# Pooling layer of a two-layer decoder trunk: rows normalised in place, windows in another order, products staggered; one division moved in the attention stage

## The edit

In `mix_prompt` the division of the previous tile's attention output is issued ahead of the fourth slot's first bias instead of behind its second. In `pool_mix` the norm writes its rows into the sequences of all eight channel tiles, which now have a tile each, ScalarE copies the buffer rows there, the tile `h_pool` is gone, TensorE forms the norm's sums first, windows come in the order 16, 8, 4, 2, and products, additions to x and sums of squares of a pair of channel tiles stand behind the windows of the next pair. The last rows for the output are gathered by ScalarE into a tile of their own.

```diff
@@ -1057,6 +1057,8 @@
                 u = SLOTS * c + f
                 if (c, 2 * f + 1) in nth_level:
                     scale_level(nth_level[c, 2 * f + 1])
+                if c and f == 3:
+                    normalise_att(c - 1)
                 if u + 1 < len(steps):
                     bias(u + 1, 0)
                 if (c, 2 * f) in nth_product:
@@ -1065,8 +1067,6 @@
                     bias(u + 1, 1)
                 if c and f == 1:
                     update_state(c - 1)
-                if c and f == 3:
-                    normalise_att(c - 1)
                 following = (c, 2 * f + 2) if f < 3 else (c + 1, 0)
                 if following in nth_level:
                     if f == 3:
@@ -2701,26 +2701,32 @@
 
 
     io, ps = k.io, k.ps
-    hT = k.sb(ctx, "h_pool", [P, KD, R])
     SEG = POOL_BUF + TD
     HEAD = POOL_BUF + SEQ
     LEN = HEAD + BD * SEG
     BUF = BD * POOL_BUF
     OUT = POOL_BUF + NS
+    order = [d for g in range(len(WINDOWS) - 1, -1, -1) for d in (2 * g, 2 * g + 1)]
     z = k.sb(ctx, "z", [P, KD, R])
-    ext = k.sb(ctx, "ext", [P, 2, LEN])
+    ext = k.sb(ctx, "ext", [P, KD, LEN])
     sums = k.sb(ctx, "sums", [P, 2, LEN])
     inv = k.sb(ctx, "inv_count", [P, len(WINDOWS), 16])
     w = k.sb(ctx, "pool_w", [P, len(WINDOWS), 2, 2 * P])
     buf = k.sb(ctx, "buf_rows", [BUF, D])
-    bufT = k.sb(ctx, "bufT", [P, KD, BUF])
+    lastT = k.sb(ctx, "last_turned", [P, KD, OUT])
     last = k.sb(ctx, "last_rows", [OUT, D])
     fix = k.sb(ctx, "first_means", [P, 16])
-    w_landed, buf_landed, out_stored = k.sems(ctx, "w_landed", "buf_landed", "out_stored")
-    turned, copied, last_turned, last_copied, z_made, multiplied, added = k.sems(
-        ctx, "turned", "copied", "last_turned", "last_copied", "z_made", "multiplied", "added")
-    norm = SummedNorm(k, ctx, hT, k.mix_w[1], square=z[:, 0:2, :], total=k.total[:])
-    squared, prefetched = k.sems(ctx, "pool_squared", "prefetched")
+    buf_landed, w_landed, out_stored = k.sems(ctx, "buf_landed", "w_landed", "out_stored")
+    turned, copied, gathered, last_turned, last_copied, z_made, multiplied, added, x_squared = k.sems(
+        ctx, "turned", "copied", "gathered", "last_turned", "last_copied", "z_made", "multiplied", "added", "x_squared")
+    norm = SummedNorm(k, ctx, None, k.mix_w[1], square=z[:, 0:2, :], total=k.total[:])
+    (prefetched,) = k.sems(ctx, "prefetched")
+
+    def prompt(d):
+        return ext[:, d, POOL_BUF:HEAD]
+
+    def segments(d):
+        return ext[:, d, HEAD:LEN].rearrange("p (b r) -> p b r", r=SEG)
 
     @block.sync
     def _(sp):
@@ -2739,22 +2745,22 @@
 
     @block.tensor
     def _(pe):
+        norm.tensor(pe)
         pe.wait_ge(buf_landed, 16)
         for d in range(KD):
             m = pe.transpose(ps[:, 4 + d // 4, (d % 4) * P:(d % 4) * P + BUF], buf[:, d * P:(d + 1) * P], k.ident[0:BUF, 0:BUF])
         m.then_inc(turned, 1)
-        norm.tensor(pe)
-        pe.wait_ge(norm.normed, KD)
+        pe.wait_ge(gathered, 1)
         for d in range(KD):
-            m = pe.transpose(ps[0:OUT, 6 + d // 4, (d % 4) * P:(d % 4 + 1) * P], hT[:, d, R - OUT:R], k.ident[:])
+            m = pe.transpose(ps[0:OUT, 6 + d // 4, (d % 4) * P:(d % 4 + 1) * P], lastT[:, d, :], k.ident[:])
         m.then_inc(last_turned, 1)
         pe.wait_ge(w_landed, 32)
         pe.wait_ge(copied, 1)
-        for d in range(KD):
-            b = 3 * (d % 2)
-            pe.wait_ge(z_made, 2 * (d // 2 + 1))
-            if d >= 2:
-                pe.wait_ge(added, d - 1)
+        for n, d in enumerate(order):
+            b = 3 * (n % 2)
+            pe.wait_ge(z_made, 2 * (n // 2 + 1))
+            if n >= 2:
+                pe.wait_ge(added, n - 1)
             for i in range(2):
                 for g in range(G):
                     m = pe.matmul(ps[:, b + g, 0:GC], w[:, d // 2, i, (d % 2) * P:(d % 2 + 1) * P],
@@ -2763,57 +2769,85 @@
 
     @block.scalar
     def _(act):
+        norm.scalar(act)
         act.wait_ge(turned, 1)
-        act.copy(bufT[:], ps[:, 4:6, :].rearrange("p b (d n) -> p (b d) n", n=P)[:, :, 0:BUF]).then_inc(copied, 1)
-        norm.scalar(act)
+        seg = ext[:, :, HEAD:LEN].rearrange("p d (b r) -> p d b r", r=SEG)
+        for half in range(2):
+            src = ps[:, 4 + half, :].rearrange("p (d n) -> p d n", n=P)[:, :, 0:BUF].rearrange("p d (b r) -> p d b r", r=POOL_BUF)
+            for d in range(4):
+                x = act.copy(seg[:, 4 * half + d, :, 0:POOL_BUF], src[:, d])
+        x.then_inc(copied, 1)
+        act.wait_ge(norm.normed, 2 * KD)
+        act.copy(lastT[:, :, 0:POOL_BUF], ext[:, :, HEAD - POOL_BUF:HEAD])
+        for d in range(KD):
+            x = act.copy(lastT[:, d, POOL_BUF:OUT].rearrange("p (b t) -> p b t", t=TD), segments(d)[:, :, POOL_BUF:SEG])
+        x.then_inc(gathered, 1)
         act.wait_ge(last_turned, 1)
         act.copy(last[:].rearrange("p (b n) -> p b n", b=2), ps[0:OUT, 6:8, :]).then_inc(last_copied, 1)
-        act.wait_ge(multiplied, KD)
-        for d in range(KD):
-            act.wait_ge(added, d + 1)
-            act.activation(z[:, d, :] if d else k.total[:], k.xT[:, d, :], ACT.Square).then_inc(squared, 1)
+        for n, d in enumerate(order):
+            act.wait_ge(added, n + 1)
+            if n % 2 == 0:
+                act.wait_ge(multiplied, n + 2)
+            act.activation(z[:, d, :] if n else k.total[:], k.xT[:, d, :], ACT.Square).then_inc(x_squared, 1)
 
     @block.vector
     def _(dve):
-        norm.vector(dve)
-        dve.memset(ext[:, :, 0:POOL_BUF], 0.0)
-        dve.memset(sums[:], 0.0)
-        dve.wait_ge(copied, 1)
-        dve.wait_ge(w_landed, 32)
-        dve.drain()
-        for d in range(KD):
-            e = ext[:, d % 2, :]
-            wi = d // 2
-            seg = e[:, HEAD:LEN].rearrange("p (b r) -> p b r", r=SEG)
-            dve.tensor_copy(e[:, POOL_BUF:HEAD], hT[:, d, 0:SEQ])
-            dve.tensor_copy(seg[:, :, 0:POOL_BUF], bufT[:, d, :].rearrange("p (b r) -> p b r", r=POOL_BUF))
-            dve.tensor_copy(seg[:, :, POOL_BUF:SEG], hT[:, d, SEQ:R].rearrange("p (b t) -> p b t", t=TD))
-            dve.drain()
+        def window(n):
+            d = order[n]
+            wi, e, seg = d // 2, ext[:, d, :], segments(d)
             src, reach = e, 1
-            for n in range(wi + 1):
-
-                dst = sums[:, n % 2, :]
+            for i in range(wi + 1):
+
+                dst = sums[:, i % 2, :]
                 dve.tensor_tensor(dst[:, reach:LEN], src[:, reach:LEN], src[:, 0:LEN - reach], ALU.add)
                 dve.drain()
                 src, reach = dst, 2 * reach
             zp, zs = z[:, d, 0:SEQ], z[:, d, SEQ:R].rearrange("p (b t) -> p b t", t=TD)
-            dve.scalar_tensor_tensor(zp, src[:, POOL_BUF:HEAD], 1.0 / reach, e[:, POOL_BUF:HEAD], ALU.mult, ALU.subtract)
+            dve.tensor_tensor(fix[:], src[:, POOL_BUF:POOL_BUF + 16], inv[:, wi, :], ALU.mult)
             sseg = src[:, HEAD:LEN].rearrange("p (b r) -> p b r", r=SEG)
             dve.scalar_tensor_tensor(zs, sseg[:, :, POOL_BUF:SEG], 1.0 / reach, seg[:, :, POOL_BUF:SEG], ALU.mult, ALU.subtract)
-
-            dve.tensor_tensor(fix[:], src[:, POOL_BUF:POOL_BUF + 16], inv[:, wi, :], ALU.mult)
+            dve.scalar_tensor_tensor(zp[:, 16:SEQ], src[:, POOL_BUF + 16:HEAD], 1.0 / reach, e[:, POOL_BUF + 16:HEAD], ALU.mult, ALU.subtract)
             dve.drain()
             dve.tensor_tensor(zp[:, 0:16], fix[:], e[:, POOL_BUF:POOL_BUF + 16], ALU.subtract).then_inc(z_made, 1)
             dve.drain()
-        for d in range(KD):
-            dve.wait_ge(multiplied, d + 1)
+
+        def add(n):
+            d = order[n]
+            dve.wait_ge(multiplied, n + 1)
             x = grouped(k.xT[:, d, :])
-            dve.scalar_tensor_tensor(x, bank_cols(ps, 3 * (d % 2)), k.pool_s[:, d:d + 1], x, ALU.mult, ALU.add).then_inc(added, 1)
-        dve.wait_ge(squared, 1)
-        for d in range(1, KD):
-            dve.wait_ge(squared, d + 1)
-            dve.tensor_tensor(k.total[:], k.total[:], z[:, d, :], ALU.add)
-            dve.drain()
+            dve.scalar_tensor_tensor(x, bank_cols(ps, 3 * (n % 2)), k.pool_s[:, d:d + 1], x, ALU.mult, ALU.add).then_inc(added, 1)
+
+        def sum_square(n):
+            dve.wait_ge(x_squared, n + 1)
+            if n:
+                dve.tensor_tensor(k.total[:], k.total[:], z[:, order[n], :], ALU.add)
+                dve.drain()
+
+        dve.memset(ext[:, :, 0:POOL_BUF], 0.0)
+        dve.memset(sums[:, :, 0:POOL_BUF], 0.0)
+        norm.sum_up(dve)
+        for d in order:
+            dve.scalar_tensor_tensor(prompt(d), k.xT[:, d, 0:SEQ], norm.weight[:, d:d + 1], k.total[:, 0:SEQ],
+                                     ALU.mult, ALU.mult).then_inc(norm.normed, 1)
+            dve.scalar_tensor_tensor(segments(d)[:, :, POOL_BUF:SEG], k.xT[:, d, SEQ:R].rearrange("p (b t) -> p b t", t=TD),
```

(18 more changed lines are left out.)

## What the kernel has to compute

```python
POOL_WINDOWS = (2, 4, 8, 16)            # one per group of 256 channels
POOL_BUF = 15
# layer 1
h = rmsnorm(x, mix_norm[1])
ext = concatenate([prev, h], axis=1)    # prev: the last 15 normalised rows of each sample
mean = (sum of the last `window` rows of ext) / min(rows so far, window)
z = mean - h                            # per group of 256 channels
y = (z @ w_pool[group]) * scale         # 256 x 256 per group
x = x + y
buf = ext[:, -15:]                      # an output
# layer 0, attention of a query
p = softmax(lg)                         # lg: scaled q.k over the selected keys
att = p @ v
```

## The kernel as it stood

| | before |
|---|---|
| time, median of 3 runs | 3216.59 us |
| span of the profiled execution | 3214.9 us |
| PE busy | 2944.9 us (92%) |
| DVE busy | 1730.0 us (54%) |
| ACT busy | 790.2 us (25%) |
| POOL busy | 476.5 us (15%) |
| first issue of the pooling stage, first issue of the next stage | 2162.26, 2280.17 us |

### One profiled run, no edit

How to read it: one execution, slowest core, us unless ns; L and a number is a source line. 1 busy time by engine, 2 the same in 40 slices (tenths; PEclk the granted TensorE clock), 3 DMA queues, 4 the chain that set the end, 5 groups by cost and what they waited for, 6 DMA issues and landing times. The chain is left out here.

```text
span 3214.9 us, 41921 instructions
## 1 busy us (share of the span) xinstructions
PE 2944.9 (92%) x17340; PEld 2519.7 (78%) x17340; DVE 1730.0 (54%) x2107; ACT 790.2 (25%) x1124; POOL 476.5 (15%) x486
## 2 busy tenths in 40 slices
PE   7999999898788788999999999882799999999998
PEld 6754444563566488999999999881699999999988
DVE  4699969965666544343333434638533343433553
ACT  3213431350455223111111111410311111111222
POOL 3242345646432030000000000000000000000000
PEclk9999999999899889999999999996899999999999
DMA  6501110657210231111111110110111111111011
GB/s 202 157 14 55 55 42 21 186 166 234 79 50 27 59 117 46 53 40 53 40 53 40 40 53 24 49 41 29 45 44 50 40 53 40 47 46 53 17 50 69
DMA packets 157723, 207.42 MB, mean 65 GB/s; under 512 B 14582, under 2 KB 118686, under 8 KB 157517
## 3 DMA queue, kind: packets, MB, share of 16 engines
q1 hardware_dynamic: 142549, 154.17, 15.0%
q0 software_dynamic: 14976, 50.35, 5.2%
HBM read 182.00 MB, written 22.71 MB: 64 GB/s over the span
## 5 line engine op out<-in xcount | busy, mean ns | idle before, releaser
L2103 PE MATMUL ps<-h_split,w_split 128*128 128x352 f32 x7488 | 1217.2, 324 | 17.7 <-DVE w_split L2573 8.2
L2103 PEld LDWEIGHTS ps<-h_split,w_split 128*128 128x128 f32 x7488 | 1207.8, 189 | 24.6 <-issue 12.4
L2103 PE MATMUL ps<-hidden,w_split 128*128 128x352 f32 x3456 | 566.3, 323 | 0.0
L2103 PEld LDWEIGHTS ps<-hidden,w_split 128*128 128x128 f32 x3456 | 558.1, 188 | 0.0
L2611 DVE TENSOR_TENSOR xT<-xT,ps 128x1056 f32<-128x1056 f32 x176 | 220.5, 1253 | 203.1 <-PE ps L2103 202.9
L374 PE MATMUL ps<-w_chunk,hT 128*128 128x512 f32 (+1 forms) x720 | 318.4, 596 | 0.0
L374 PEld LDWEIGHTS ps<-w_chunk,hT 128*128 128x128 f32 (+1 forms) x720 | 126.9, 181 | 171.3 <-issue 166.8
L2590 DVE TENSOR_TENSOR hT<-hT,ps 128x1056 f32<-128x1056 f32 x44 | 55.0, 1254 | 362.0 <-PE ps L2103 362.0
L2464 ACT CAST w_split<-hT 128x2048 fp32r<-128x2048 f32 (+1 forms) x82 | 145.3, 1772 | 388.2 <-PE ps L2103 388.2
L2573 DVE TENSOR_TENSOR w_split<-hT,w_split 128x2048 fp32r<-128x2048 f32 (+1 forms) x82 | 175.0, 2134 | 80.5 <-ACT w_split L2464 79.3
L2600 DVE TENSOR_TENSOR hT<-hT,ps 128x1056 f32<-128x1056 f32 x44 | 55.2, 1254 | 234.0 <-PE ps L2103 234.0
(11 more groups left out here) (356 smaller groups left out, 3246.5 us busy)
## 6 DMA issues: line engine op xcount, KB each, us to landing
hT<-in_w_up SPq DMA_DIRECT2D x44, 1024.0 KB, 5.2
hT<-in_w_down SPq DMA_DIRECT2D x22, 1024.0 KB, 4.9
w_chunk<-in_w_in SPq DMA_DIRECT2D x5, 2048.0 KB, 8.7
hT<-in_w_ple_gate SPq DMA_DIRECT2D x16, 512.0 KB, 3.9
xT<-in_x_prompt SPq DMA_DIRECT2D x8, 512.0 KB, 4.7
w_gate_tile<-in_w_in SPq DMA_DIRECT2D x8, 512.0 KB, 5.2
w_out_raw<-in_w_out SPq DMA_DIRECT2D x8, 512.0 KB, 4.3
x_rows<-in_x_prompt SPq DMA_DIRECT2D x16, 256.0 KB, 2.7
```

Source lines behind the costliest of these rows:

```text
L2103: m = pe.matmul(out, w[a], x[b][:, g * GC:(g + 1) * GC], start=first and i == 0, stop=last and i == 2)
```

## Expected

Both places were taken as bound by order, not by a full engine. Pooling 7.5 + 7.9 - 0.8 + 2 + 13, about 30 us, and attention 14 us less: 3172 us, 8 times in 10 between 3158 and 3188.

## Measured

Change in run time: -1.6%.

The kernel went from 3216.18 us (median of 4 runs beside it) to 3165.67 us (3164.31 to 3166.48, 4 runs): ratio 0.9837, 95% interval 0.9824 to 0.9851, 50.5 us less. The prediction was 3172 us with a range of 3158 to 3188.

The account below looks back on a forecast made before the run.

Parts of the forecast that it names:

- The front of the pooling stage: Pooling stage ahead of VectorE's reciprocals: issuing the statistic first puts transfer and turning beside the norm, 7.5 us less.
- Rows written straight into the sequences: Pooling stage: normalising in place removes one 0.69 us copy and two short ones per channel tile, 7.9 us over eight.
- memset less split norm: Pooling stage: the large memset in front goes, about 2 us, while the split norm adds about 0.8 us.
- the forecast's opening: Both places the change touches, in the pooling and attention stages, are bound by order, not by a full engine.
- The stagger: Pooling stage: six of eight products and additions lie between windows, so the 36.6 us behind the windows becomes 24, 13 less.
- Longest first brings little: Pooling stage: ordering windows longest first itself brings little but a short last window; no size given.
- The division ahead of the biases: Attention stage: ready when TensorE arrives, the division delays the biases by its own 0.7 us; 14 of 24.7 us waiting saved.
- The way to a slower kernel: Later biases stall scores, ScalarE squares hold VectorE at every pair, next-stage weights land late: 3225 us; slower by over 0.2%: 0.02.

## Review

### Why the prediction was right in direction and range, and where a term was too small

The change removed 50.5 us (3216.18 to 3165.67 us, ratio 0.9837, interval 0.9824 to 0.9851). The main cause is the pooling stage, which fell from 117.9 to 87.2 us because VectorE, which carries it almost alone, no longer waits for TensorE at six of its eight additions to x behind all its other work, nor for a transfer ahead of the norm, nor copies rows that could be written in place. VectorE's waiting in the stage fell by 22.0 us and its work by 8.7. The second cause is the division in the attention stage, which fell from 261.0 to 239.1 us. The forecast counted 30 us for the first and 14 for the second; 30.7 and 21.9 were measured, and some 2 us were lost elsewhere, in code that did not change.

- **The front of the pooling stage: 7.5 us forecast, 7.47 measured.** The reciprocals began 9.66 us behind the stage's first issue and now begin 2.19 us behind it. With the buffer rows alone turned (transposed by TensorE) first again the stage took 6.1 us more. Of the remaining 1.3 us, 1.1 come, by the traces, from ScalarE, whose table load of 1.28 us now lies in its wait instead of behind the copy of the buffer rows. The prediction put the whole 7.5 us down to the transfer and the turning and gave no working for the size, so that the number came out this near is in part luck.
- **Rows written straight into the sequences: 7.9 us forecast for the copies, 8.04 measured in the windows; 1.2 us for memset less split norm, 1.47 measured.** No run put the copies back; this part is read from the trace, where they are gone. It is work removed from VectorE and not order, so the forecast's opening, that the stage is bound by order alone, holds for the larger part only. The additions of the windows themselves are untouched: 1190 elements take 1.40 us before and after. The Trainium skill (VectorE: DVE Perf Modes, the section on the TRN2 errata) gives (N + 151)/0.96 ns for an addition of two fp32 tensors of N elements per partition; the estimate from it for 1190 elements is 1397 ns, and the trace, with a median of 1399 ns in the kernel before, agrees.
- **The stagger: 13 us forecast, 13.7 measured.** Additions to x and sums of squares took 36.6 us behind the windows and now take 22.9 us, with waits of 1.23, 0.23 and 2.23 us left. With the stagger alone undone the stage took 100.4 us, 13.2 us more, and VectorE again waited for TensorE ahead of six additions, 15.5 us in all.
- **"Longest first brings little": it brings 2.2 us.** The prediction saw only a short last window in it. With the shortest windows first the stage took 89.4 us. The last pair's products then follow 10.88 us of idle TensorE, run at a granted clock of 0.76 and take 9.55 us; with the longest first they follow 1.72 us, run at 1.00 and take 7.34 us.
- **The division ahead of the biases: 14 of 24.7 us forecast, 21.9 us measured in the stage. This term was mis-sized.** The step that failed was to take TensorE's waiting as the upper bound and to subtract from it. Ahead of the biases, so the prediction, the division is ready when TensorE arrives, and only its own 0.7 us and the like are lost. It was not ready: six of the eight waits remain, 8.9 us in all, the longest 2.63. So the waiting fell by 15.8 us (24.7 to 8.9), near the forecast but not for its reason; and behind five of the seven waits in question TensorE's granted clock was 0.50 to 0.66 for the next 4 us, and its instructions there took 7.4 us longer than they do now. That this was the clock, and not the earlier start of ScalarE's work, is shown by the kernel before with products that nobody reads in the wait: the division as late as ever, the clock 1.00 behind all seven turns, the stage from its second turn of the keys to its last 226.9 us against 233.5, and the kernel 3211.24 us against 3217.52, ratio 0.9979 (0.9969 to 0.9988). Waiting and clock make 23.2 us, and 21.9 arrived; where the other 1.3 us went no run shows.
- **The way to a slower kernel**, late weights for the next stage, squares that hold VectorE at every pair and biases that stall the scores, was not seen: one square was waited for, 1.23 us, which the forecast had counted. Moving the division alone gave 3198.53 us against 3217.52, and the next stage's first weighted products began 5.36 us behind its first issue both before and after.

Half and full are the two levels here: 28 identical instructions took 3.68 us behind a wait, in a stretch with a mean clock of 0.59, and 2.16 without it, at 1.00; a mean of 0.50 in a whole stretch means 1.2 GHz, 1.00 means 2.4. The Trainium skill (TensorE: Matmul & The Clock Gate, section "What's actually happening") lists these two states of the array's clock, the slow one by default and after idleness and the fast one once the engine has been kept busy. By that rule a wait ahead of matrix products can cost its own length and then the slow stretch behind it; the traces agree for five of the seven waits, with 15.8 us of waiting gone and 7.4 us of slow instructions with it.

### What to carry to other kernels

Where one engine carries a stage and another waits for it in turn, put the second engine's work of one pair of tiles behind the first engine's work of the next pair, and price it by the waits that remain in the tail: here 36.6 us became 22.9. Where TensorE waits in a loop, look at the granted clock of the stretch behind the wait as well as at the wait, since removing 15.8 us of waiting gave 21.9 us. And when tiles of unequal length can come in any order, let the last products follow a short wait: here that was worth 2.2 us of 89.4.

### What the runs showed of the hardware

A wait's length alone did not tell whether the clock fell: behind waits of 2.65 and 2.77 us it was 0.59 and 0.61, behind one of 2.90 us it was 1.00. Behind a wait of 2.28 us ahead of the same turn it was 1.00 in the changed kernel and 0.59 with the division moved alone. Filling the wait with products that nobody reads kept it at 1.00 in seven of seven and made the kernel 6.3 us faster, with 3.7 us more matrix work in six tiles and 1.5 us in the seventh. The stretch behind the pooling stage, the same code in every run, took between 931.1 and 938.2 us in the profiled executions, so differences of a few us between kernels are read from the stage that was changed rather than from the whole time.
